# Splitting the rows of the weight transfers: 256 of 4096 bytes where there were 128 of 8192

## The chip, the cores and the metric

One Trainium2 chip; the program runs on all 8 of its cores at once, each on its own 64 of the 512 tokens, without any exchange between them. The metric is the device time of the slowest core in microseconds (us).

## The reference

A layer of a streaming encoder on x of shape (1, 512, 2048), all in float32, in three sub-layers with residual additions, and a last RMSNorm:

```
n = rmsnorm(h, g_mix); proj = n @ w_in              # 2048 x 3072: u, v and a pooled part
h = h + concat(spatial gating(u, v), pooling(xp)) @ w_out
h = h + cross_attention(h, mem)                     # 4 heads, 256 memory tokens, w_q, w_kv, w_o
n = rmsnorm(h, g_peer)
idx, gates = top 16 of 128 x 128 product keys, 8 heads (n @ w_query, sub_keys)
h = h + sum over 128 experts: gate * gelu(u_table[idx] . n) * v_table[idx]
out = rmsnorm(h, g_final)
```

Each core so reads all dense weights, and for each of its 64 tokens 128 rows of 2048 float32 from the table `peer_u` and up to as many from `peer_v`.

## The kernel before

**Weights.** The host lays all dense weights out as 120 units of 1 MiB, in the order of use: 8 of stage v, 8 pool, 8 u, 16 out, 16 q, 16 key, 16 val, 16 o, 16 query. A unit is [128 partitions, 2048 float32], one contiguous row of 8,192 bytes to a partition, and holds four 128 x 512 tiles. It lands in one of `RAW` = 15 slots of the tile `w_raw`. SP (SyncE) issues the units in order in `load_unit` (L294). From unit 15 on it first waits until PE is done with the unit that held the slot (`unit_done`). Each slot has a semaphore, `w_landed`, which stands 16 higher when all of the unit has landed. Between the units SP issues a few other loads: small tables after unit 8 (`sguw`, `sgub`, `bands`, `poolw`, L301 to L304), the memory tokens `memf`, the keys `keyf`, and at the end the gain `g_row`.

**PE** works through the units in order (`unit`, L1049 and L1063), and each waits for its own `w_landed`. Folds and the attention's products stand between them in a fixed order. Behind unit 107 + 4i stand the scores of head pair i of the expert retrieval, from which DVE finds the 16 best experts of two heads (`best_keys`, `best_pairs`, `expert_numbers`) for all 64 tokens.

**Gathers.** POOL (GpSimd) then issues 128 indirect loads in order in `gather`: 64 of `peer_u` (L347) and 64 of `peer_v` (L352), each of 128 rows of 8,192 bytes, 1 MiB. There are 11 slots. Gathers 0 to 2 go to `z_slot`, 3 to 9 to `raw_slots` (which lie where the first seven slots of `w_raw` are), gather 10 to `hgd_slot`, then round again. Gather 0 waits for the first indices; 3 to 9 for PE to be done with units 105 to 111, whose slots they take; gather 10 for all 120 units:

```
                if n < ZSLOTS:
                    pool.wait_ge(unit_done, FIRST["o"])
                elif n < ZSLOTS + GRAW:
                    pool.wait_ge(unit_done, N_UNITS - RAW + n - ZSLOTS + 1)
                elif n < SLOTS:
                    pool.wait_ge(unit_done, N_UNITS)
```

From gather 11 on, each waits until DVE (L951, the dot product with the token) or PE (L1329, the weighted sum) has used the slot. DVE's loop over the 64 gathers of `peer_u` also finds the experts of head pairs 2 and 3, after the gathers 3 to 5 and 9 to 11. The sums over `peer_v` follow, some on DVE (L985), most on PE (L1329); rows that another token of the same group already brings in are marked and not read.

Of the kernel before, what the change touches and what calls it, by code (L numbers as in the profile page):

```python
# [51 lines left out]
COLS = 512  # L52
BLOCK = 4
# [13 lines left out]
RAW = 15  # L67
# [17 lines left out]
def hybrid_block(nc, wts, x_win, mem_f, const, sgu_w, sgu_b, band, pool_w, keys, g_fin, peer_u, peer_v, out):  # L85
# [8 lines left out]
    def at(name, shape, dt, offset):  # L94
        return nc.alloc_sbuf_tensor_at(name, shape, dt, offset=offset)
# [3 lines left out]
    w_raw = at("w_raw", [P, RAW, BLOCK, COLS], F32, r_raw)  # L99
# [125 lines left out]
    with ctx:  # L225
# [7 lines left out]
        def sem(name):  # L233
            return ctx.enter_context(nc.semaphore(name))

        w_landed = [sem(f"w_landed{n}") for n in range(RAW)]
# [52 lines left out]
        @block.sync  # L289
        def _(sp):  # L290
            def load_unit(u):
                if u >= RAW:
                    sp.wait_ge(unit_done, u - RAW + 1)
                sp.dma_start(w_raw[:, u % RAW].rearrange("p k n -> p (k n)"), wts[u]).then_inc(w_landed[u % RAW], 16)  # L294

            sp.dma_start(cst[:, 0:C_FOLD], const[:, 0:C_FOLD]).then_inc(cst_in, 16)
            sp.dma_start(x_fm[:, :, :], x_win).then_inc(x_in, 16)
            for u in range(N_UNITS):
                load_unit(u)
                if u == 8:  # L300
                    sp.dma_start(sguw[:, :, :], sgu_w).then_inc(mix_in, 16)  # L301
                    sp.dma_start(sgub[0:1, :, :], sgu_b[0:1]).then_inc(mix_in, 16)
                    sp.dma_start(bands[:, :, :], band).then_inc(mix_in, 16)
                    sp.dma_start(poolw[:, :, :], pool_w).then_inc(mix_in, 16)  # L304
                if u == FIRST["out"] + 4:
                    sp.dma_start(memf[:, :, :], mem_f).then_inc(memf_in, 16)
                if u == FIRST["o"] + 8:

                    sp.wait_ge(sc_ps, 8)
                    sp.dma_start(keyf[:, :, :], keys).then_inc(key_in, 16)  # L310
            sp.wait_ge(unit_done, N_UNITS)
            sp.dma_start(g_row[:, :], g_fin).then_inc(gfin_in, 16)
            sp.wait_ge(od_ok, 1)
            sp.wait_ge(oa_ok, 1)
            sp.dma_start(out[:, 0:2 * COLS], res[0:TOK].rearrange("p b n -> p (b n)")).then_inc(o_st, 16)
            sp.wait_ge(o_st, 16)
            sp.wait_ge(o_st1, 16)
# [1111 lines left out]
```

## Time and profile before

| | us |
|---|---|
| median of 3 timed runs (lowest, highest) | 775.23 (774.43, 776.11) |
| span of the profiled execution, slowest core | 772.5 |
| spans of the eight cores | 768.7 to 772.5 |

The span is counted from the first to the last instruction; the time of a run includes what lies around it. In the profile, PE is TensorE, DVE VectorE, ACT ScalarE, POOL GpSimd, SP SyncE. Queue 1 is that of SP's transfers, queue 0 that of POOL's gathers; both are served by the same 16 DMA engines. A packet in the profile's count is one row that an engine moves, or one marker of a few bytes with which it reports that its share is done, 16 to a transfer.

### The profile page before, as it was taken

Reading aid. Unit: us, or ns where it says so; the run is one execution under the profiler, and the core shown is the slowest. Engines: PE = TensorE matmul, PEld = TensorE weight load, DVE = VectorE, ACT = ScalarE, POOL = GpSimd, SP = SyncE. Lnnn points to the kernel's source line nnn. Section 1 sums busy time; section 2 is a strip of 40 time slices with the busy share of each in tenths; the row PEclk is TensorE's granted clock in tenths of the full one; section 3 lists DMA queues with packets and bytes.
Section 4 is the critical chain, followed back from the end, with each engine's and each line's share of the span. In section 5 each row is a group of like instructions: output and inputs, shape, how many; then the busy total and the mean of one; then the engine's idle time right before and its main releaser. Section 6 shows DMA issues by size and latency. Waiting matters only on the chain.

```text
span 772.5 us, 7610 instructions; the slowest of 8 cores (768.7 to 772.5 us)
## 1 busy us (share of the span) xinstructions
PE 589.9 (76%) x2778; PEld 307.2 (40%) x2778; DVE 339.8 (44%) x873; ACT 158.8 (21%) x424; POOL 213.4 (28%) x137
## 2 busy tenths in 40 slices
PE   3999979888899999978868657352460499998864
PEld 1544523333356654433323545252350353543211
DVE  3011010111012110012567999999999996352201
ACT  0110100111112011102202999410680000000001
POOL 3000000000000000000134458868385875344300
PEclk9999988999999999999975659655555579999999
DMA  8999999999999999999999999999999999999993
GB/s 262 334 348 346 332 339 339 346 347 322 350 343 344 337 335 340 343 339 340 337 339 347 337 332 338 344 339 337 333 342 345 331 316 326 341 343 322 338 344 117
DMA packets 36921, 255.54 MB, mean 331 GB/s; under 512 B 5494, under 2 KB 5750, under 8 KB 6007
## 3 DMA queue, kind: packets, MB, share of 16 engines
q1 hardware_dynamic: 18372, 131.86, 50.3%
q0 software_dynamic: 18432, 122.93, 46.7%
q8 instruction: 22, 0.36, 0.2%
q10 hardware_dynamic: 80, 0.26, 0.2%
q14 instruction: 15, 0.12, 0.1%
HBM read 265.81 MB, written 0.52 MB: 345 GB/s over the span
## 4 chain that ended last, share of the span: by engine, by line
PE 37%; DMA 34%; DVE 26%; issue 1%; ACT 0%; POOL 0%; SPq 0%; POOLq 0%; DVEq 0%
DMA w_raw<-weights 23%; DVE raw_slots L951 12%; PE ps_g L1063 10%; PE ps_g L1329 8%; PE ps_g L1049 7%; DMA raw_slots<-peer_v,v_idx 7%; DVE z_slot L951 4%; DMA raw_slots<-peer_u,idx 3%; PE ps_t L1073 3%; DVE ps_x L779 2%; PE ps_x L1123 2%; PE ps_s L1103 2%; DVE acc L985 1%; DVE hgd_slot L951 1%; DVE ob_c L752 1%
## 5 line engine op out<-in xcount | busy, mean ns | idle before, releaser
L1063 PE MATMUL ps_g<-w_raw,op 128*64 128x512 f32 x512 | 124.8, 615 | 24.7 <-DMA w_raw<-weights 24.7
L347 POOL DMA_INDIRECT z_slot<-peer_u,idx x18 | 34.7, 1925 | 383.5 <-DVE idx L730 367.0
L951 DVE SCALAR_TENSOR_TENSOR raw_slots<-raw_slots,n 128x2048 f32<-128x2048 f32 x41 | 92.9, 2291 | 3.4 <-DMA raw_slots<-peer_u,idx 3.2
L347 POOL DMA_INDIRECT raw_slots<-peer_u,idx x41 | 76.5, 1867 | 25.7 <-DVE raw_slots L951 13.9
L1329 PE MATMUL ps_g<-raw_slots,foldc 128*64 128x512 f32 x288 | 67.4, 607 | 8.3 <-DMA raw_slots<-peer_v,v_idx 8.3
L1063 PEld LDWEIGHTS ps_g<-w_raw,op 128*64 128x64 f32 x512 | 33.9, 139 | 84.3 <-issue 50.6
L1049 PE MATMUL ps_g<-w_raw,xg 128*128 128x512 f32 x128 | 57.5, 609 | 12.6 <-DMA w_raw<-weights 12.6
L352 POOL DMA_INDIRECT raw_slots<-peer_v,v_idx x40 | 50.6, 1265 | 47.5 <-PE ps_g L1329 26.4
L1073 PEld LDWEIGHTS ps_t<-cst,ysb 128*128 128x128 f32 x304 | 38.4, 198 | 33.2 <-issue 30.8
L1063 PE MATMUL ps_g<-w_raw,hgd 128*64 128x512 f32 x128 | 36.7, 700 | 14.7 <-DMA w_raw<-weights 14.7
L607 DVE TENSOR_TENSOR h<-h,ps_t 128x256 f32<-128x256 f32 x8 | 3.4, 421 | 100.9 <-PE ps_t L1073 100.9
L951 DVE SCALAR_TENSOR_TENSOR z_slot<-z_slot,n 128x2048 f32<-128x2048 f32 x18 | 40.9, 2289 | 7.7 <-DMA z_slot<-peer_u,idx 6.4
L1073 PE MATMUL ps_t<-cst,ysb 128*128 128x64 f32 x304 | 43.7, 289 | 0.7 <-ACT ysb L390 0.7
L390 ACT ACTIVATE ysb<-ps_g 128x512 f32<-128x512 f32 x20 | 11.9, 597 | 151.9 <-PE ps_g L1063 147.6
L1049 PEld LDWEIGHTS ps_g<-w_raw,xg 128*128 128x128 f32 x128 | 24.7, 195 | 42.3 <-issue 42.3
L1261 PE MATMUL ps_x<-tab_late,oat 128*128 128x128 f32 x64 | 15.2, 416 | 32.0 <-DVE ps_x L779 32.0
L1329 PEld LDWEIGHTS ps_g<-raw_slots,foldc 128*64 128x64 f32 x288 | 19.3, 139 | 50.0 <-issue 32.4
L571 ACT ACTIVATE out_sq<-ps_g 128x512 f32<-128x512 f32 x2 | 1.2, 597 | 160.9 <-PE ps_g L1329 160.9
L352 POOL DMA_INDIRECT z_slot<-peer_v,v_idx x18 | 27.7, 1539 | 18.8 <-PE ps_g L1329 12.7
L1329 PE MATMUL ps_g<-z_slot,foldc 128*64 128x512 f32 x120 | 27.9, 599 | 5.5 <-DMA z_slot<-peer_v,v_idx 5.5
L631 DVE TENSOR_TENSOR t_fm<-ps_t,cst 128x256 f32<-128x256 f32 x16 | 6.8, 425 | 57.2 <-PE ps_t L1073 57.2
L1243 PE MATMUL ps_t<-cst,oa 128*128 128x128 f32 x64 | 14.7, 354 | 21.5 <-ACT oa L518 21.5
(248 smaller groups left out, 821.1 us busy)
## 6 DMA issues: line engine op xcount, KB each, us to landing
w_raw<-weights SPq DMA_DIRECT2D x120, 1024.0 KB, 33.4
memf<-mem_f SPq DMA_DIRECT2D x1, 2048.0 KB, 36.2
x_fm<-x_win SPq DMA_DIRECT2D x1, 1024.0 KB, 7.2
poolw<-pool_w SPq DMA_DIRECT2D x1, 1024.0 KB
keyf<-keys SPq DMA_DIRECT2D x1, 1024.0 KB, 28.3
raw_slots<-peer_u,idx POOLq DMA_INDIRECT x41
raw_slots<-peer_v,v_idx POOLq DMA_INDIRECT x40
z_slot<-peer_u,idx POOLq DMA_INDIRECT x18, 21.1
```

Of the source, the lines that this page charges most:

```text
L347: pool.indirect_dma_start(slot[n % SLOTS], None, peer_u, bass.IndirectOffsetOnAxis(ap=idx[:, i, k:k + 1], axis=0)).then_inc(rows_in[n % SL ...
L352: pool.indirect_dma_start(slot[n % SLOTS], None, peer_v, bass.IndirectOffsetOnAxis(ap=v_idx[:, j:j + 1], axis=0), bounds_check=NE - 1, oob ...
L779: dve.scalar_tensor_tensor(at_key, iota[:, :], ab[:, 1, n:n + 1], at_key, ALU.is_equal, ALU.mult, accum_out=both[:, n:n + 1]).then_inc(lk_ ...
L951: dve.scalar_tensor_tensor(rows, rows, 1.0, n3[:, :], ALU.mult, ALU.mult, accum_out=dots[:, i, k:k + 1]).then_inc(dot_ok, 1)
L1049: ins = pe.matmul(bank[:, :], xg[:, k], w, start=j == 0 and n == 0, stop=last and n == BLOCK - 1)
L1063: ins = pe.matmul(bank[half, :], a, w, start=j == 0 and n < 2, stop=last and n >= 2)
L1073: ins = pe.matmul(ps_t[e % 2][:, c * TOK:(c + 1) * TOK], ysb[:, e % 2, c * P:(c + 1) * P], fold_m, start=True, stop=True)
L1103: ins = pe.matmul(ps_s[:, M:2 * M], t_fm[:, k].rearrange("p a t -> p (a t)"), memf[:, k], start=k == 0, stop=k == KT - 1)
L1123: ins = pe.matmul(ps_x[(2 + c) % 3][:, n * P:(n + 1) * P], memt[:, m, k * P:(k + 1) * P], probT[:, p, m], start=m == 0, stop=m == MT - 1)
L1243: ins = pe.transpose(ps_t[s % 2][:, n % FOUR * P:n % FOUR * P + P], oa[:, n], ident)
L1261: ins = pe.matmul(ps_x[s % 2][:, n % FOUR * P:n % FOUR * P + P], oat[:, n], table, start=True, stop=True)
L1329: ins = pe.matmul(ps_g[b][s * TOK:(s + 1) * TOK, :], foldc[:, i, k], slot[m % SLOTS][:, c * COLS:(c + 1) * COLS], start=False, stop=n == T ...
```

## The change

The transfer of a unit gets an argument that limits the length of a row. The bytes, their places, the slot, the wait ahead of it and the semaphore stay as they are.

```diff
             def load_unit(u):
                 if u >= RAW:
                     sp.wait_ge(unit_done, u - RAW + 1)
-                sp.dma_start(w_raw[:, u % RAW].rearrange("p k n -> p (k n)"), wts[u]).then_inc(w_landed[u % RAW], 16)
+                sp.dma_start(w_raw[:, u % RAW].rearrange("p k n -> p (k n)"), wts[u], max_dma_last_dim=2 * BLOCK * COLS).then_inc(w_landed[u % RAW], 16)
```

`BLOCK` is 4 and `COLS` is 512, so the limit is 4096.

## Rows read from the trace of the kernel before

**Rows 1.** The page: its head, the DMA line in 40 slices, queues.
```profile
span 772.5 us, 7610 instructions; the slowest of 8 cores (768.7 to 772.5 us)
...
DMA  8999999999999999999999999999999999999993
...
q1 hardware_dynamic: 18372, 131.86, 50.3%
q0 software_dynamic: 18432, 122.93, 46.7%
```
**Rows 2.** Windows: length, busy us of PE, PEld, DVE, ACT, POOL; PEclk, DMA share, GB/s.
```profile
211.00:292.00 81.00, 80.30 (x462) 48.87 (x464) 13.67 (x31) 12.49 (x21) 0.00 (x0) 1.00 1.00 340
...
500.00:600.00 100.00, 37.70 (x162) 33.30 (x162) 96.47 (x200) 31.59 (x105) 64.03 (x33) 0.53 0.99 339
```
**Rows 3.** The chain in order of time: start us, us, what.
```profile
104.62 33.79 DMA w_raw<-weights
...
315.79 68.20 DMA w_raw<-weights x2
...
386.22 25.38 DMA raw_slots<-peer_u,idx
...
439.04 2.30 DVE hgd_slot L951 x2
...
704.63 26.76 DMA raw_slots<-peer_v,v_idx
```
**Rows 4.** Line 294: durations of an issue in ns; time to landing; SP's waits.
```profile
L294 SPq DMA_DIRECT2D w_raw<-weights x120: 327/2625/7879, 1.7 to 365.2; - x120
...
DMA to landing us min/median/max: 10.8/33.4/38.4
...
SPq L294 <- PE ps_g L1063: 160.3, 76, 7.7
```
**Rows 5.** Queue 1 at 10:380, 34:42, 100:112, 765:772.5 us: packets, MB, share.
```profile
q1 hardware_dynamic: 17333, 125.55, 99.4%
...
q1 hardware_dynamic: 596, 2.64, 98.1%
...
q1 hardware_dynamic: 415, 4.07, 97.2%
...
q1 hardware_dynamic: 80, 0.26, 9.7%
```
**Rows 6.** Both queues at 386:399 us, then at 399:412 us.
```profile
DMA packets 601, 4.40 MB, mean 338 GB/s; under 512 B 64, under 2 KB 64, under 8 KB 64
...
q0 software_dynamic: 348, 2.62, 59.4%
q1 hardware_dynamic: 253, 1.78, 40.2%
...
q0 software_dynamic: 572, 4.14, 91.2%
q1 hardware_dynamic: 46, 0.32, 8.3%
```
**Rows 7.** Timeline of PE: first and last of the last four units.
```profile
393.04 3.68 PE L1063 MATMUL ps_g<-w_raw,hgd 128*64 128x512 f32 x8 [4.14 <-DMA w_raw<-weights]
...
411.26 3.02 PE L1063 MATMUL ps_g<-w_raw,hgd 128*64 128x512 f32 x8 [2.33 <-DMA w_raw<-weights]
```
**Rows 8.** Timeline of DVE: the second and the fourth gather's product.
```profile
400.15 2.29 DVE L951 SCALAR_TENSOR_TENSOR z_slot<-z_slot,n 128x2048 f32<-128x2048 f32 x1 [2.72 <-DMA z_slot<-peer_u,idx]
...
411.62 2.29 DVE L951 SCALAR_TENSOR_TENSOR raw_slots<-raw_slots,n 128x2048 f32<-128x2048 f32 x1 [3.22 <-DMA raw_slots<-peer_u,idx]
```
**Rows 9.** POOL's issues of gathers 0 and 10; queue 0 within 382:388 us.
```profile
382.27 1.15 POOL L347 DMA_INDIRECT z_slot<-peer_u,idx  x1 [367.01 <-DVE idx L730]
...
415.06 0.94 POOL L347 DMA_INDIRECT hgd_slot<-peer_u,idx  x1 [20.22 <-PE ps_g L1063]
...
q0 software_dynamic: 18, 0.15, 7.3%
```

## The prediction

> **What bounds the kernel now.** I read the page first: span and busy shares, the slices of the DMA line, the queues, the chain. PE is busy for 76% and DVE for 44%, but the DMA line stands at 9 tenths in every slice but the first and the last, and the two big queues together fill 97% of 16 engines' span [rows 1]. So bytes over rate is the time: 255.54 MB in 772.5 us. Then the windows: 340 GB/s in a stretch of weights in which the chain belongs to PE, and 339 with gathers alone, at a DMA share of 1.00 and 0.99 [rows 2]. No stretch leaves the queues room to catch up. The chain in order of time says what the engines make of it: weights (pieces of some 34 us from 104.62 on, then 68 us from 315.79), then the fourth gather (386.22 to 411.6), DVE until 620, PE until 702, and, from 704.63 on, gathers again up to the end [rows 3]. A piece of 34 us is the queue in front of a 1 MiB transfer: at 340 GB/s one unit takes 3.08 us, so 11 stand in line.
>
> The sum is made against the profiled span, 772.5 us. The median timed is 775.23, 2.7 more, and I put the same 2.7 on top.
>
> **What the change does, part by part.** The edit adds one argument to 120 transfers at L294. Bytes, slots, waits and semaphores stay. 120 x 128 = 15,360 rows become 30,720, so queue 1 goes from 18,372 packets to some 33,700; gathers keep their 8,192-byte rows. If the argument counted elements and not bytes, a row (2,048 elements) would stay whole and nothing would change; that is part of a rival below.
>
> *Issue.* An issue at L294 takes 0.33 us when nothing holds it and 2.6 in the median, because it waits for room in the queue [rows 4]. Twice the rows at worst doubles the 0.33; 0.65 us lies under the 3.08 that a unit takes to move. Taken as 0; 120 x 0.33 = 40 us of SP's time if it were ever bare, which it isn't, since SP stands waiting anyway.
>
> *Depth.* The median time to landing is 33.4 us, 11 units. If the room is counted in rows, 5.5 units or 17 us will stand in the queue; if in transfers, 33.4 stays. SP waits on PE 76 times, 7.7 us at the longest [rows 4], and 17 us of queued work covers that. Taken as 0; without cover each such wait would show its excess over the queue as DMA idle time.
>
> *Cost of a packet.* How long do 4,096-byte rows hold an engine? The long row: 370 us x 16 x 99.4% over 125.55 MB is 46.9 us of engine time per MB, at 7.2 KB per packet. Within it, at 34 to 42 us, pass the small tables (2,048 and 1,024 bytes a row): 8 x 16 x 98.1% over 2.64 MB is 47.6 us per MB at 4.4 KB per packet, close to the 3.9 KB that the weight queue will have. That is 1.5% more, on the 370 us of weights +5.7 us. It is an upper bound by a short row, and such rows scatter: 100 to 112 us, with 8 KB rows alone, gives 12 x 16 x 97.2% / 4.07 = 45.9, which is 2.2% below the mean. The other end is the store at the end: 64 rows of 4,096 bytes and 16 markers in 7.5 x 16 x 9.7% = 11.6 us, 44.8 us per MB, 4.5% below the long row, though nothing else was moving; taken over the weights, 370 x 4.5% = -17 us [rows 5]. Between, I look at what sets 340. It is the same for ordered weight rows and for gathers of scattered rows (0.503 x 16 x 772.5 / 131.86 = 47.1 us per MB on queue 1, 47.0 on queue 0), and the same with both in flight, 338 GB/s [rows 1, 6]. A limit that cares for neither order nor queue looks like one outside the engines, and then a few ns more per packet are mostly covered by waiting. I take +1 us.
>
> The Trainium skill (DMA: Bandwidth & Descriptors, section on SWDGE vs HWDGE vs iDMA) has a load stream in 1 MiB transfers with 4 KiB rows at about 702 GB/s for two cores of a memory together. By it, each core would have 351 and not 340, and the weights would come 3% sooner; no run here shows that yet.
>
> *Who gets the engines from 387 to 412.* This is where the change bites. Gather 0 is issued at 382.27, and queue 0's first packets run just before 388 [rows 9]. Four units (116 to 119) still land after that: PE starts them from 393.04 to 411.26, four starts 6.1 us apart, twice 3.08 [rows 7]. The gathers come just as far apart: DVE starts on three of them from 400.15 to 411.62, 5.7 us apart, each time after waiting for the DMA [rows 8]. So on the engine that is last, the queues take turns, 8 KB each. On the average engine weights are long gone: 40.2% of the engines' time at 386 to 399, 8.3% at 399 to 412 [rows 6], in which 0.32 MB moved though two whole units landed. Engines are apart by several us, and a landing is that of the slowest.
>
> If a turn is one packet, a turn of weights is now half as large. On the last engine 64 turns then move 4 KB + 8 KB for the last four units, where 32 turns move 8 KB + 8 KB: 1.5 times as long. From 388 to 411.3 is 23.3 us; it becomes 35, and unit 119 lands near 423, 12 us later. Gathers come sooner, every 4.3 us (5.7 x 0.75), and the fourth, which the chain runs through, at about 406 instead of 411.6.
>
> Who waits for unit 119? Gather 10 (hgd_slot) waits for unit_done 120 in POOL's queue, with every later gather behind it. It is issued at 415.06, 3.8 us after PE starts the unit [rows 7, 9]. In its place: 423 + 3.8 = 427. From an issue to first bytes passed 5 us (382.3 to 387.5), so bytes come at 432 where it was 420. What covers this? Gathers 0 to 9 are 10.49 MB; 2.62 + 4.14 = 6.76 of them moved by 412 [rows 6], and 3.73 MB at 340 GB/s last until 423. Now there is 3 us of cover, afterwards a hole: 9 us for the average engine, 3 for the last one (429 to 432, its two remaining gathers after 423 at 3 us each). Which counts? If landings keep to the slowest engine, 3, less about 1 because it runs more freely while the others are idle; if total bytes count, 9. Range +2 to +9; I take +4, nearer the low end, as slots and chain both go by the landing on the last engine. DVE isn't hurt: it reaches gather 10 at 439 [rows 3], and that would land near 436.
>
> The same page of the Trainium skill (section on queues, rings and completion order) says that an engine drains a whole packet of some 9 to 17 descriptors before it changes rows. By that a turn would be a whole share of a transfer, shares would not move with the row size, and this step would be 0.
>
> **Sum.** 772.5 + 4 + 1 + 0 + 0 = 777.5; with 2.7 outside the span, **780.2 us**.
>
> **The rivals.**
> (B) *The packet price is paid in full.* +5.7 with the overlap's +2 to +9, or at least 782: 783 to 790. For it: engines are 99.4% busy, so nothing visible absorbs work. Against it: one short row, in the scatter.
> (C) *No difference*, 773.7 to 776.7. Either a turn is several rows and takes as many bytes as before, or other engines' last packets reach further and fill the hole, or the rows were not split. (By the page's rule on turns it is this case.) For it: the row pair 40.2% and 8.3% shows an average engine that has little weight traffic left to be delayed. The step is only about the last engine. It decides if gather 10 is issued by 418.
> (D) *Faster.* The place is the rate of queue 1 from 12 to 384 us: if shorter rows share the memory better, by 3%, the gain is 3% of the 370 us, 11, less what it can't collect where SP waits for PE's slots (some 80 us, 211 to 292, 2.4 us): -9, or -4 if the overlap takes its lower half back: 766 to 771. It decides from about 1.5% (345 GB/s in the window 10 to 380), where it outweighs my +5. A smaller form: DVE's chain from the fourth gather starts 5.6 us sooner and gather 10 is not late, at most -5. Against it: gathers at random rows are no slower than ordered rows, so the rate has shown no taste for a pattern. By the page cited first it is case D.
>
> **How the numbers follow.** The forecast (+2 to +9, 777 to 784) gets 0.42, B 0.16, C 0.20, D 0.22. About 0.2%, 1.5 us, can be told from nothing. Faster 0.22, same 0.20, slower 0.58. The likeliest case has 777 to 784. The range must hold 8 in 10: it takes C and the forecast whole, the nearer half of B (to 787) and the nearer part of D (from 768): 768 to 787.
>
> **What would show it.** Queue 1: some 33,700 packets, same bytes. GB/s at 10 to 380 us: 339 to 340; 336 or less is B, 345 or more D. Time to landing: about 17 us if the depth is in rows. PE's starts on units 116 to 119 about 9 us apart, DVE's on gathers 1 to 3 about 4.3. POOL's wait before hgd_slot grows from 20.2 to about 32 us, and the DMA share at 423 to 432 falls visibly under 0.9. If the units stay 6 us apart, my main step is wrong; if the hole is there and the end hasn't moved, it was given back between DVE's and PE's stretches. An unchanged POOL wait would leave me only the packet price.

## The result: 1.6% slower, 787.0 us

| | before | after |
|---|---|---|
| median of the timed runs (us) | 775.10 | 787.04 |
| ratio, 95% interval | 1 | 1.0157 (1.0144 to 1.0171) |
| span of the profiled execution (us) | 772.5 | 785.1 |

Forecast were 780.2 us in a range of 768 to 787. The change came out 11.9 us slower, against 5 that were forecast: right in sign, too small by more than half, and at the very end of the range. Executions in which the cores of one die run some per cent longer at a lower granted clock are left out of every ratio here and below; after the change one of four is such (801.9 us), and without it the median is 786.9.

The page of the changed kernel: head, the rate in 40 slices (GB/s), queues, transfers at L294.

```profile
span 785.1 us, 7610 instructions; the slowest of 8 cores (774.5 to 785.1 us)
...
GB/s 263 338 327 330 340 320 337 340 325 337 326 341 330 330 340 322 342 325 340 345 321 328 254 337 338 345 339 321 335 338 342 337 331 338 336 335 336 337 339 145
...
q1 hardware_dynamic: 33732, 131.86, 50.7%
q0 software_dynamic: 18432, 123.11, 46.4%
...
w_raw<-weights SPq DMA_DIRECT2D x120, 1024.0 KB, 23.0
```

Against [rows 1] queue 1 carries the same bytes in 15,360 packets more: the rows are split. The limit of 4096 so counts bytes. Two things are new: one slice of 254 GB/s, near 440 us, and a landing after 23.0 us where it took 33.4 [rows 4].

Queue 1 of the changed kernel at 10:380 us, and both queues at 386:399, 399:412, 412:425 and 425:438 us.

```profile
q1 hardware_dynamic: 31408, 122.89, 100.2%
...
DMA packets 912, 4.19 MB, mean 322 GB/s; under 512 B 59, under 2 KB 59, under 8 KB 743
q1 hardware_dynamic: 727, 2.80, 64.4%
...
DMA packets 766, 4.32 MB, mean 332 GB/s; under 512 B 61, under 2 KB 61, under 8 KB 417
q1 hardware_dynamic: 379, 1.46, 34.5%
...
DMA packets 653, 4.35 MB, mean 335 GB/s; under 512 B 76, under 2 KB 76, under 8 KB 167
q1 hardware_dynamic: 105, 0.37, 8.7%
...
DMA packets 416, 3.03 MB, mean 233 GB/s; under 512 B 46, under 2 KB 46, under 8 KB 48
```

Before, queue 1 moved 125.55 MB from 10 to 380 us [rows 5]. Now it is 122.89, at full share: 2.66 MB late, 8.0 us at 333 GB/s. From 386 to 438 another 1.9 MB are lost: 15.89 MB pass, where before 4.40 + 4.46 + 4.54 + 4.38 = 17.78 did. The last of the four windows alone accounts for 1.35 of it, 4.0 us, and the one behind it, 438 to 451, for another 1.3 us (304 GB/s where it was 339, rows below). 8.0 + 1.6 + 4.0 + 1.3 = 14.9 us, of which the span shows 12.6; from 380 to 386 us 0.4 of it come back (360 GB/s where it was 337), and the rest is not followed here.

The timelines of the changed kernel, PE's four last units, DVE's second and fourth gather, and POOL's gathers 9 and 10 (start us, duration, what, idle before it).

```profile
399.68 3.38 PE L1063 MATMUL ps_g<-w_raw,hgd 128*64 128x512 f32 x8 [6.20 <-DMA w_raw<-weights]
408.71 3.68 PE L1063 MATMUL ps_g<-w_raw,hgd 128*64 128x512 f32 x8 [4.61 <-DMA w_raw<-weights]
417.84 3.68 PE L1063 MATMUL ps_g<-w_raw,hgd 128*64 128x512 f32 x8 [4.11 <-DMA w_raw<-weights]
426.76 3.50 PE L1063 MATMUL ps_g<-w_raw,hgd 128*64 128x512 f32 x8 [5.24 <-DMA w_raw<-weights]
...
403.59 2.29 DVE L951 SCALAR_TENSOR_TENSOR z_slot<-z_slot,n 128x2048 f32<-128x2048 f32 x1 [2.71 <-DMA z_slot<-peer_u,idx]
...
412.84 2.29 DVE L951 SCALAR_TENSOR_TENSOR raw_slots<-raw_slots,n 128x2048 f32<-128x2048 f32 x1 [2.17 <-DMA raw_slots<-peer_u,idx]
...
398.77 2.91 POOL L347 DMA_INDIRECT raw_slots<-peer_u,idx  x1 [0.30 <-DVE idx L730]
431.04 3.05 POOL L347 DMA_INDIRECT hgd_slot<-peer_u,idx  x1 [29.36 <-PE ps_g L1063]
```

The units come 9.0 us apart where it was 6.1 [rows 7], the gathers 4.6 where it was 5.7 [rows 8]. POOL holds gather 10 back for 29.4 us instead of 20.2 [rows 9]; and then, with little queued, the engines run empty. The windows over that place, first two of the kernel before, then those of the changed one (busy us of PE, PEld, DVE, ACT, POOL; PEclk, DMA share, GB/s):

```profile
425.00:438.00 13.00, 9.10 (x53) 7.85 (x51) 12.79 (x25) 12.79 (x44) 7.86 (x6) 0.76 0.99 337
438.00:451.00 13.00, 8.10 (x34) 6.71 (x32) 12.51 (x33) 12.94 (x42) 2.08 (x3) 0.50 0.98 339
```

```profile
412.00:425.00 13.00, 5.41 (x18) 1.98 (x16) 11.38 (x32) 0.94 (x2) 0.00 (x0) 0.63 1.00 335
425.00:438.00 13.00, 10.07 (x35) 4.13 (x36) 12.83 (x22) 2.97 (x6) 6.35 (x3) 0.63 0.69 233
438.00:451.00 13.00, 8.55 (x55) 7.58 (x53) 12.41 (x40) 12.76 (x43) 10.56 (x9) 0.76 0.99 304
```

Not every core has this hole. POOL's wait is 28.6 to 32.8 us on all eight, but on cores 1 and 7 the DMA share stays at 0.99 or more from 425 to 451 us, and these two end first, at 778.0 and 774.5 us. Cores 4 and 5, where the share falls to 0.69 and 0.70 from 425 to 438, end last, at 785.1 and 784.0. In core 7's window below, the engines move 377 GB/s at a share of 1.00, while core 6 moves 283 at 0.86:

```profile
425.00:438.00 13.00, 9.68 (x44) 6.04 (x44) 12.79 (x28) 5.49 (x14) 10.25 (x6) 0.63 1.00 377
```

Unit 119 has a second waiter. The chain runs from it over PE to the tables that ACT builds for the sums (L515). ACT starts on them 14.3 us later than before, and at 475 to 483 us DVE waits for PE's product of them (L1253). The first table before and after, and DVE's wait after, which the kernel before doesn't have:

```profile
423.91 2.45 ACT L515 ACTIVATE dist<-iota,nab 128x128 f32<-128x128 f32 x8
...
438.17 2.45 ACT L515 ACTIVATE dist<-iota,nab 128x128 f32<-128x128 f32 x8
...
DVE ob_c L752 <- PE ps_s L1253: 8.1, 1, 8.1
```

All eight cores have this wait, of 5.1 to 10.9 us, and it doesn't set the end: core 7 has 7.9 us of it without the hole and ends 4.1 us later than before, and on the slowest core the DMA share is 0.99 or more from 438 to 600 us. So the loss beyond the slower rate goes by the hole. No run takes this wait away by itself.

### The profile page after: what moved, and what is told of

The parts are those of the page before. It is cut to its first block, busy times and chain, and to the rows that moved or that the text cites. A ratio compares the mean times of both kernels' runs of the same rounds, so it can differ in the third digit from the quotient of the medians.

```text
span 785.1 us, 7610 instructions; the slowest of 8 cores (774.5 to 785.1 us)
## 1 busy us (share of the span) xinstructions
PE 591.9 (75%) x2778; PEld 304.1 (39%) x2778; DVE 339.8 (43%) x873; ACT 158.7 (20%) x424; POOL 215.3 (27%) x137
## 4 chain that ended last, share of the span: by engine, by line
DMA 41%; PE 32%; DVE 18%; ACT 6%; issue 2%; SPq 1%; POOLq 0%; ACTq 0%; DVEq 0%
DMA w_raw<-weights 28%; DMA raw_slots<-peer_v,v_idx 10%; PE ps_g L1063 10%; PE ps_g L1049 8%; DVE raw_slots L951 7%; PE ps_g L1329 4%; DVE z_slot L951 3%; DMA hgd_slot<-peer_v,v_idx 3%; ACT dist L515 3%; PE ps_t L1073 2%; DVE ps_x L779 2%; PE ps_x L1123 2%; PE ps_s L1103 2%; ACT ob L524 2%; DVE acc L985 1%
## 5 line engine op out<-in xcount | busy, mean ns | idle before, releaser
L1063 PE MATMUL ps_g<-w_raw,op 128*64 128x512 f32 x512 | 127.9, 629 | 24.2 <-DMA w_raw<-weights 23.9
L347 POOL DMA_INDIRECT z_slot<-peer_u,idx x18 | 36.3, 2019 | 380.0 <-DVE idx L730 371.5
L347 POOL DMA_INDIRECT raw_slots<-peer_u,idx x41 | 74.0, 1804 | 21.9 <-issue 11.3
L1049 PE MATMUL ps_g<-w_raw,xg 128*128 128x512 f32 x128 | 60.4, 633 | 12.2 <-DMA w_raw<-weights 12.2
L352 POOL DMA_INDIRECT raw_slots<-peer_v,v_idx x40 | 50.4, 1261 | 52.8 <-PE ps_g L1329 33.4
L1073 PEld LDWEIGHTS ps_t<-cst,ysb 128*128 128x128 f32 x304 | 36.8, 191 | 33.5 <-issue 31.3
L390 ACT ACTIVATE ysb<-ps_g 128x512 f32<-128x512 f32 x20 | 11.9, 597 | 158.0 <-PE ps_g L1063 158.0
L1073 PE MATMUL ps_t<-cst,ysb 128*128 128x64 f32 x304 | 42.0, 281 | 0.7 <-ACT ysb L390 0.7
```

The costliest lines, as they stand in the source:

```text
L347: pool.indirect_dma_start(slot[n % SLOTS], None, peer_u, bass.IndirectOffsetOnAxis(ap=idx[:, i, k:k + 1], axis=0)).then_inc(rows_in[n % SL ...
L352: pool.indirect_dma_start(slot[n % SLOTS], None, peer_v, bass.IndirectOffsetOnAxis(ap=v_idx[:, j:j + 1], axis=0), bounds_check=NE - 1, oob ...
L1049: ins = pe.matmul(bank[:, :], xg[:, k], w, start=j == 0 and n == 0, stop=last and n == BLOCK - 1)
L1063: ins = pe.matmul(bank[half, :], a, w, start=j == 0 and n < 2, stop=last and n >= 2)
L1073: ins = pe.matmul(ps_t[e % 2][:, c * TOK:(c + 1) * TOK], ysb[:, e % 2, c * P:(c + 1) * P], fold_m, start=True, stop=True)
```

## The experiments

Theory P: each extra row costs the engine that moves it some ns, and the engines' waiting doesn't absorb them. Theory H: turns are by the row, so the last weights come late and a hole opens behind gather 10. Rival R: it is the shallower queue that costs the rate, and rows by themselves cost nothing.

The runs were on four chips: e1 to e4 on one on which the kernel before took 784.2 us, e5 to e7 on a second (784.5), e8 to e11 on a third (776.5), e12 on a fourth (783.6). Each ratio is against the kernel before on the same chip. The times expected for e1 to e4 were worked out for the 775 us of the first measurement, so their differences are what to compare.

**e1, rows of 4096 for the first 108 units alone**

```diff
-sp.dma_start(..., wts[u])
+sp.dma_start(..., wts[u], max_dma_last_dim=4096 if u < 108 else 8192)
```

> Rows of 4096 bytes for units 0 to 107 only; the last twelve units keep 8192. Theory P+H (a price per row on the weight stretch, plus a hole behind the last units because the turns of weights are half as large): the rate from 10 to 380 us stays at 333 GB/s, but the last four units come 6 us apart again, the POOL wait before hgd_slot falls from 29 to about 20 us and the hole at 425 to 438 is gone; about 782 to 784 us, that is +7 to +9 over before. If the hole is nothing but the late sum of the slower rate: 786 to 787 as with the whole change. If the price is not in the rows but only in the tail: 775.

Measured: 791.5 us, 1.0103 (1.0078 to 1.0128), +8.1 us, as expected. The last units start at 403.51, 410.00, 416.32 and 422.26, some 6 us apart again, and POOL's wait is 19.3 us.

**e2, rows of 4096 for the last twelve units alone**

```diff
+... max_dma_last_dim=4096 if u >= 108 else 8192)
```

> Rows of 4096 bytes for units 108 to 119 only, 8192 before. Theory P+H: rate to 350 us 340 GB/s as before, last units 9 us apart, POOL wait about 30 us, a hole of some 4 us of lost bytes behind it: 778 to 781 us. With the depth of the queue as the cause of everything: 776 or less, as only the last 12 units see a shallow queue. With the price of the rows alone: 776 (12 of 120 units, a tenth of 8 us).

Measured: 791.6 us, 1.0090 (1.0066 to 1.0114), +7 us, where +3 to +6 were expected. The window 425:438 us of e1, then that of e2, and e2's last four units:

```profile
425.00:438.00 13.00, 11.42 (x47) 7.88 (x46) 12.44 (x41) 5.91 (x16) 10.09 (x7) 0.50 1.00 342
```

```profile
425.00:438.00 13.00, 6.78 (x28) 2.94 (x24) 12.66 (x28) 0.98 (x2) 2.43 (x2) 0.63 0.43 155
...
404.46 3.68 PE L1063 MATMUL ps_g<-w_raw,hgd 128*64 128x512 f32 x8 [7.59 <-DMA w_raw<-weights]
414.26 3.68 PE L1063 MATMUL ps_g<-w_raw,hgd 128*64 128x512 f32 x8 [4.22 <-DMA w_raw<-weights]
423.06 3.03 PE L1063 MATMUL ps_g<-w_raw,hgd 128*64 128x512 f32 x8 [3.11 <-DMA w_raw<-weights]
431.14 3.33 PE L1063 MATMUL ps_g<-w_raw,hgd 128*64 128x512 f32 x8 [5.05 <-DMA w_raw<-weights]
```

The two parts come apart. Without short rows at the end there is no hole (share 1.00) and 8.1 us are still lost. With short rows in the last twelve units alone the hole is there, larger than in the first trace of the whole change: 2.01 MB from 425 to 438 us and 3.5 MB from 438 to 451, where e4 on the same chip moves 4.3 and 4.4. That is 9.4 us of bytes, of which the time shows 7. Both theories stand, each for its own part. POOL's wait in e2 is 33.7 us, and DVE's wait for the tables is there again (6.8 us); e1 and e4 don't have it.

**e4, rows of 8192, but no more than 7 units in the queue**

```diff
             def load_unit(u):
                 if u >= RAW:
                     sp.wait_ge(unit_done, u - RAW + 1)
+                if u >= 7:
+                    sp.wait_ge(w_landed[(u - 7) % RAW], 16 * ((u - 7) // RAW + 1))
```

> Rows of 8192 bytes as before, but SP waits ahead of unit u until unit u-7 has landed, so that no more than 7 units stand in the queue, as many as the changed kernel had (23 us to landing). Theory P (rows cost): rate 340 GB/s, 775 to 777 us, and only the distance between the fastest and the slowest engine shrinks. Rival R (the shallow queue costs the rate): 333 GB/s and some 782 us, with 8192-byte rows.

Measured: 1.0016 (0.9992 to 1.0039), at 335 GB/s from 10 to 380 us and 22.4 us to landing. Rival R falls. The last units start 6.0 us apart (400.80 to 418.89) and POOL's wait is 22.3 us, so the shallow queue isn't what sets them 9 us apart either.

**e3, rows of 2048 throughout**

> All units in 512 rows of 2048 bytes. Theory P: going to 4096 took the rate from 340 to 333 GB/s, 7 to 8 us on 370; if each further row costs the same, there are three times as many extra rows, so the rate falls to about 320 and the weight stretch takes 23 to 25 us more than before; with the hole 4 to 10 us more: 803 to 810 us. If the price is that of a shallower queue and not of rows, it depends on how many us of work stand in it (11 to 15 us here): anything between 787 and 800, with a DMA share under 0.98 in the weight stretch. If memory is the limit and 333 was an effect of order: about 787 again.

Measured: 822.4 us, 1.0497 (1.0471 to 1.0522), +38 us. That is more than was expected (+28 to +35): 335 GB/s (e4) falls to 312 at 10 to 380 us, which is 27 us on 370, and a slice of 168 GB/s stands for the hole; POOL's wait is 43.5 us. Units 115 to 117 start at 418.92, 434.54 and 448.97, 15 us apart: if a turn of gathers is 8 KB and one of weights 2 KB, a unit takes 2.5 times the 6.1 us, 15.3. The price grows with the rows, at full share. Queue 1 at 60:250 us, rows of 8192 (e4), then 4096 (e1), then 2048 (e3): packets, MB, share.

```profile
q1 hardware_dynamic: 8617, 63.78, 99.7%
```
```profile
q1 hardware_dynamic: 15731, 62.20, 99.9%
```
```profile
q1 hardware_dynamic: 28810, 59.04, 100.1%
```

190 us x 16 x share over MB gives 47.5, 48.8 and 51.5 us of engine time per MB. One MB has 122 rows more at 4096 and 366 more at 2048, so an extra row costs 11 ns of engine time in both.

**e5, the whole change on a chip with e6 and e7**

> The changed kernel once more, beside the next two on the same chip. The part runs gave +1.0% for the first 108 units (rows) and +0.9% for the last twelve (hole). If the two are independent the whole stands at 1.019; if the hole is smaller here, because the engines are only some 5 us apart with the shorter rows and not 10, at 1.014 to 1.017, as measured first.

Measured: 798.7 us, 1.0187 (1.0160 to 1.0215), +14 us, which is what e1 and e2 give together (1.0193), on another chip. The first chip had 1.0157, and the two intervals overlap by a thin margin; the guess that the hole would be smaller in the whole change than in e2 isn't borne out here.

**e6, short rows, gathers 6 to 9 held back until unit 116 is done**

```diff
-                    pool.wait_ge(unit_done, N_UNITS - RAW + n - ZSLOTS + 1)
+                    pool.wait_ge(unit_done, N_UNITS - 3 if n >= 6 else N_UNITS - RAW + n - ZSLOTS + 1)
```

> The changed kernel, rows of 4096 throughout, but gathers 6 to 9 wait until PE is done with unit 116, so that fewer gathers stand against the last three units. Theory H (weights get a third of the last engine's time while gathers are there): the last units come 4 to 6 us apart once the six gathers are through, POOL issues gather 10 some 5 us earlier, the hole shrinks, 2 to 4 us faster than the whole change; the rate of 333 in the weight stretch stays. If the shares of the turns are not the cause: the same time or, with fewer gathers queued, slower by the wait.

Measured: 1.0193 (1.0164 to 1.0223), the same as the whole change. On core 1, whose mean granted clock of 0.86 is that of e5, the last units start at 405.99, 415.22, 425.29 and 433.88, still 9 us apart; cores 0, 2 and 3 show the same. The design was at fault: six gathers give 48 turns to an engine, in which weights advance by 48 rows of 4096, three units. So the hold ends before it has changed anything.

**e12, the same with gathers 2 to 9 held back**

> Rows of 4096 throughout, and gathers 2 to 9 wait until PE is done with unit 116, so only two gathers stand against the last four units (in e6_held six did, and those six were enough to keep the units 9 us apart for all of the stretch). Theory H (turns): unit 116 comes late by the two gathers, the others some 3 to 4 us apart; gather 10 is issued less than 12 us after gather 9 and has some 15 us of gathers ahead of it; no hole behind it, DMA share 0.98 or more from 420 to 445. If the hole is worth 6.6 us, as e5_whole less e1_head has it, the kernel comes to +1.0% over before; what it loses is that DVE gets gathers 2 to 5 some 10 us later, which its chain may turn into as much time as the hole cost: then +1.5 to +1.9% with another wait in its place. If the hole is not from the turns it stays, with a wait of 25 us or more ahead of gather 10.

Measured: 1.0145 (1.0096 to 1.0195), near the +1.5 to +1.9% that were expected with another wait in place of the hole. The slowest core's windows:

```profile
412.00:425.00 13.00, 12.15 (x56) 5.23 (x56) 2.69 (x3) 1.92 (x4) 6.55 (x7) 0.86 0.57 161
425.00:438.00 13.00, 9.78 (x50) 6.36 (x49) 11.22 (x30) 4.80 (x13) 11.16 (x7) 0.74 0.98 311
```

Two gathers are through after 16 turns, in which the weights advance by one unit. Unit 116 starts at 412.15, 9.8 us behind the one before it; unit 117 follows at 416.79, 4.6 us later, and the last two in one go from 419.75. Gather 10 goes out 3 us after gather 9, without a wait for the last unit. As theory H has it, the hole behind gather 10 is closed (0.98). But the held gathers are issued at 416.6 and need some 5 us to bring anything, and the weights are through by then: the hold digs its own hole, one window earlier (161 GB/s). The interval is too wide to rank it against e5.

**e7, two units to a transfer, rows of 16384**

```diff
+                    two = wts[u:u + 2].rearrange("a p n -> (a p n)").rearrange("(p m) -> p m", p=P)
+                    sp.dma_start(w_raw[:, u % RAW:u % RAW + 2].rearrange("p s k n -> p (s k n)"), two)...
```

> The kernel before, but 84 of its 120 units (15 to 104, but for the last slot of each round) come two to a transfer of 2 MiB in 128 rows of 16384 bytes; the host lays the two units of a pair out together. The first and the last fifteen stay single. Theory P (each row costs an engine 8 to 10 ns): 42 x 128 = 5376 rows fewer, 8 to 10 ns on 16 engines: 2.7 to 3.4 us, 0.35 to 0.4% faster, rate up by 3 GB/s between 60 and 350 us. If rows of 8192 already sit at what memory gives: no difference, 1.000. If landing two units at a time starves PE: slower by up to 3 us.

Measured: 792.2 us, 1.0103 (1.0076 to 1.0129), slower. Queue 1 at 60:250 us, and windows at 250:312 us:

```profile
q1 hardware_dynamic: 4629, 63.82, 99.5%
...
250.00:270.00 20.00, 20.00 (x114) 13.04 (x112) 4.27 (x9) 3.51 (x7) 0.00 (x0) 0.81 1.01 344
270.00:290.00 20.00, 20.00 (x94) 12.26 (x92) 2.12 (x5) 1.37 (x2) 0.00 (x0) 0.81 0.92 311
290.00:312.00 22.00, 21.75 (x106) 12.15 (x104) 3.72 (x8) 1.97 (x5) 0.00 (x0) 0.81 0.77 241
```

Half the packets in the first stretch bring nothing (47.4 us per MB, like the 47.5 of single units). In the second, PE is busy throughout, at a clock of 0.81 where e5 has 1.00, and SP waits for two free slots at a time: the queue runs dry at 241 GB/s. Whether the clock or the pairs of slots starts it wasn't separated. The cores' spans over the timed runs speak for both together. Where a core's mean granted clock was 0.85 or more, its span with pairs was 776 to 781 us, about the 779 of the kernel before. At 0.82 to 0.84 it was 782 to 792, while the kernel before took 778 to 780 at 0.84. So at the higher clock the pairs neither gain nor lose, and the 3 us that theory P promised aren't there.

**e8 to e11, the weight transfers alone**

```diff
+            for u in range(0, N_UNITS):
+                if u >= 16:
+                    sp.wait_ge(landed[u % 16], 16 * (u // 16))
+                sp.dma_start(w_raw[:, u % 16], wts[u], max_dma_last_dim=R)...
```

> Only the 120 weight transfers, 16 slots, each waiting for nothing but its slot's last landing, and a store of part of a slot; no engine computes anything, so the output is not the layer's. Rows of 8192. By the kernels: some 335 to 340 GB/s at full share, 47.5 us of engine time per MB, all cores loading at once.

> The same with 4096-byte rows. Theory P (8 to 10 ns for each extra row, not absorbed by the engines' waiting): 2.0 to 2.3% slower than the 8192 stream, 370 us to 378. If the price in the kernel came from slots, PE or the tail: less than 0.5% here.

> The same with 2048-byte rows. Theory P, a fixed price per row: 6 to 8% over the 8192 stream, 8 to 10 ns for each of 46,080 extra rows. If the price grows faster than the rows: over 9%.

> The same bytes as 60 transfers of 2 MiB in 128 rows of 16384 bytes (the content of a slot is not a unit's here). Theory P: 7680 rows fewer at 8 to 10 ns on 16 engines, 3.8 to 4.8 us, 1.0 to 1.3% faster than the 8192 stream. If memory is the limit from 8192 on: within 0.3% of it.

| row | 16384 | 8192 | 4096 | 2048 |
|---|---|---|---|---|
| median of 2 (us) | 386.21 | 386.51 | 392.49 | 408.75 |
| over 8192 | -0.1% | | +1.5% | +5.8% |

Queue 1 at 20:360 us in e11, e8, e9 and e10 in turn:

```profile
q1 hardware_dynamic: 7934, 115.56, 100.1%
```
```profile
q1 hardware_dynamic: 15909, 115.88, 99.9%
```
```profile
q1 hardware_dynamic: 29435, 113.45, 100.3%
```
```profile
q1 hardware_dynamic: 54611, 108.45, 100.6%
```

These runs leave out all of the layer but the transfers, with 16 slots, each free as soon as its unit has landed. 340 x 16 x share over MB: 47.1, 46.9, 48.1 and 50.5 us per MB. The price is there with no compute and no gathers: 6.0 us for 15,360 rows over 16 engines is 6 ns a row by the times (the two runs with 8192 are 2.3 us apart), 10 by the rows of the profile; for 2048, 8 and 10. Expected were 2.0 to 2.3% for 4096 and 6 to 8% for 2048, so by the times the price is a little under theory P's. But from 16384 to 8192 nothing is paid, where theory P had 1.0 to 1.3%, though the share is 1.00 in both. Theory P's straight line ends there. It may be that an engine's waiting covers a row's cost as long as rows are few; no run shows that. The 16384-byte rows also came in transfers of 2 MiB.

## Why the prediction was wrong, step by step

*The bound.* Right: bytes over rate, and engines at full share.

*Issue and depth.* Taken as 0. For the depth that held (e4). The shortest issue takes 0.43 us where it took 0.33, still far under the 3.1 of a unit. The depth was foretold as 17 us if counted in rows, 33 if in transfers; it is 23 and neither.

*The packet's cost.* This step failed: "+1 us", for "a few ns more per packet are mostly covered by waiting". Measured were 8.0 us by 380 us and 9.6 by 425. The part run e1 shows 8.1 (on another chip) and the stream alone 6.0 (on a third). The upper bound, +5.7 (5.5 by the figures that it names), was too low as well: it came from a stretch of 8 us, whose scatter the text itself had put at 2.2%. From 10 to 380 us the engine time per MB rose from 46.9 to 48.3 us, 3%, and the rate fell by 2.1%, the share having risen from 99.4% to 100.2%. The argument went from a rate that is the same for ordered and scattered rows to a limit outside the engines, and from there to a price that waiting covers. The first half may be right: core 7 moved 377 GB/s at a share of 1.00, and rows of 16384 were no faster than rows of 8192. The second half doesn't follow: all those rows were of 8192 bytes, and a shorter row costs time all the same.

The Trainium skill (DMA: Bandwidth & Descriptors, section on SWDGE vs HWDGE vs iDMA) has 702 GB/s for two cores that load with 4 KiB rows. Here the stream of that kind, on all eight cores, gives 334 for each (113.45 MB in 340 us), under the 351, and less than the 341 of 8192-byte rows; rival D falls.

*The turns.* Right in place and size: 9.0 us apart (about 9), the wait 29.4 (about 32), the hole from 425 on (423 to 432), unit 119 at 426.8 (423, and the stretch began 5 us later). The price was put at +4; the windows from 425 to 451 show 5.3 us of bytes, and the times 6 to 7 on two other chips (e2; e5 less e1), inside +2 to +9. The units' distance of 6.1, 9.0 and 15.0 us for rows of 8192, 4096 and 2048 grows by the factors 1.5 and 2.5 that turns of as many rows on either side give. Whether a turn is one row or a few, it can't tell.

By the same page of the Trainium skill (section on queues, rings and completion order), with packets of 9 to 17 descriptors to a turn, the units would have stayed 6.1 us apart as the prediction read it. The trace doesn't agree.

*Who waits.* The prediction named gather 10 alone, and "DVE isn't hurt" held as far as gather 10: DVE starts on it at 440.6 without waiting, where it was 439.0. The gathers did come sooner, and DVE reached the fourth only 1.2 us later than before, though gather 0 was issued 4.9 us later. But the tables wait for unit 119 too, and they hold DVE for 8.1 us from 475 on. It cost nothing that the DMA share shows, so it is by luck and not by the working that leaving it out did no harm to the sum.

So: rival B, priced at 783 to 790 and given 0.16, is what happened, with a packet price above the one that it was priced by.

## What to carry to other kernels

Where the DMA share stands at 1.0, don't take a row's fixed price as covered because the limit seems to lie outside the engines, and don't take it as paid either: at the same share, going from rows of 16384 to 8192 cost nothing and going on to 4096 cost 1.5%. A stream of nothing but these transfers, once with either row, tells it; here that would have given 6 of the 8 us. Splitting a stream's rows also takes its share away wherever it meets another stream with longer rows: look for everything that waits on its last transfer, and for how many us of other work stand queued in front of that. A short window of a trace is no bound for an effect smaller than the scatter of windows of its length.

## What the runs showed of the hardware

- *The depth of SP's queue is neither transfers nor rows.* In the streams the time to landing was 33.8, 22.8 and 17.3 us for rows of 8192, 4096 and 2048, or 11.0, 7.3 and 5.3 units in line (at 3.08, 3.14 and 3.29 us a unit). With 9, 17 and 33 packets of a unit on an engine, "3.4 transfers and 67 packets an engine" gives 10.8, 7.3 and 5.4. It is a fit to three points; what holds the 3.4 wasn't tried.
- *The price of a row isn't linear from 16384 on.* Engine time per MB: 47.1, 46.9, 48.1, 50.5 us for rows of 16384 to 2048. From 8192 down it is, at some 10 ns a row.
- *A DMA share of 1.00 isn't the most that the engines can move.* With every core loading a core moves 340 GB/s at a share of 1.00. In the changed kernel core 7 moved 394 GB/s at 0.99 from 431 to 438 us, while cores 4, 5 and 6 moved 144, 181 and 239.
- *Still open:* why an engine's waiting covers the price at 8192 and not at 4096; whether the price is the same when the other core of a pair is silent (not tried); whether DVE's wait for the tables would cost anything without the hole; and whether the whole change really costs more on the chip of e5 (1.9%) than on the first (1.6%).
